# One row chunk of an expert's down product in rounded parts, with a new order of work around it

## The chip, the cores and the metric

The kernel runs on one core of a Trainium2 chip. The metric is the device time of one execution in microseconds (us), from the first to the last instruction and a little around it. An engine here is TensorE (PE in the rows; PEld is its weight load), VectorE (DVE), ScalarE (ACT), GpSimd (POOL) or SyncE (SP, which issues most DMAs).

## The reference

One decoder layer over 512 tokens of 1024 features: a mixer (recurrence and attention), then a mixture of 64 experts plus a shared one, then a gated input embedding (PLE), then a final norm. The change lies in the experts. Cut to that:

```python
# 64 experts, 8 chosen per token; D_MODEL = 1024, D_EXPERT = 256
def expert_block(xb, e):                      # xb: up to 128 tokens of one expert
    return (silu(xb @ w1[e]) * (xb @ w3[e])) @ w2[e]
y_routed = segment_sum(ybuf[dest] * w_sorted, t_sorted)
h = h + y_routed + y_shared
h = h + sigmoid(rms_norm(h) @ w_pg) * (p @ w_pp)      # PLE
```

## The kernel before

After the mixer, a routing stage decides which tokens go to which expert. Then come 66 expert steps (STEPS: 64 experts and two more for experts with more than 128 tokens). Each engine runs its own program, written as `turn(e, s)`, and the engines meet at semaphores. The first four turns and the last six are written out, those between stand in a loop of four turns per iteration. Every program is in order, so what stands behind a waiting instruction waits too.

A step has this course. GpSimd gathers up to 128 token rows. TensorE transposes them (L1994), ScalarE copies them rounded (`tx`, L875: the high part), VectorE subtracts to get the low part (`x_lo`, L1373). The weights W1 and W3 of the expert (1 MB each, the "up" matrices) come by DMA into `RU`; ScalarE rounds them into `uh` in two halves (`split_up`, L887) and VectorE makes the low parts `ul` (`split_up_lo`, L1380). The upward product (`up`, L2007 to L2009) is three rounded matmuls per chunk: high by low, high by high, low by high. A rounded operand has the type fp32r; an f32 matmul takes two passes on TensorE. Then ScalarE takes the sigmoid (`sig`, L909), VectorE multiplies twice (`act_mul`, L1387 and L1389, giving silu of one half times the other), TensorE transposes the hidden rows (`hidden_T`, L2017), ScalarE copies them (`hidden_evac`, L915), and the down product (`down`, L2029) multiplies them with W2 (1 MB in `WD`): two halves of 512 columns, in each two f32 matmuls, one for each chunk of 128 hidden features. ScalarE evacuates the first half (`down_evac`, L923), VectorE the second (L1396), and GpSimd scatters the rows to memory.

TensorE's turn e holds: transposes for step e+1, index sums for step e+3, hidden transposes for step e-1, the upward product of step e, the down product of step e-1. Weights are double buffered. SP refills an up buffer for step e+3 (L595) when the low parts of step e+1 are done, and the down buffer for step e+1 (L601) when the down product of step e-1 is done; in its turn the up refill stands first.

At the end SP issues the first half of the PLE gate matrix (`load_gate(0)`, L622, 2 MB) into the place of an up buffer, in the iteration of the last step but one, ahead of the last down refill, and then the second half. ScalarE rounds four parts of the first half (L927) ahead of the last sigmoid, and VectorE makes their low parts (`gate_low`, L1503) ahead of the last gated product. After all rows are scattered, SP loads 16 planes of expert results (L659) which VectorE sums (L1568, L1569). The gain of the final norm (`gain_f`, L619) is loaded as the last steps begin.

Of the kernel before, what the change touches and what calls it, by code (L numbers as in the profile page):

```python
# [73 lines left out]
def build_layer(nc, x, p, positions, ln_mix, w_in, conv_w, conv_b, w_a, b_a, w_i, b_i, rg_lambda,  # L74
# [3 lines left out]
    with ctx:  # L78
# [42 lines left out]
        with ExitStack() as after_attention:  # L121
            WS = after_attention.enter_context(nc.sbuf_tensor("WS", [P, 10240], F32R))
        with ExitStack() as not_in_loop:
            WK = not_in_loop.enter_context(nc.sbuf_tensor("WK", [P, 16384], F32))
# [67 lines left out]
        onehot = lk(2, NT * P // 2)  # L192
        SL = lk(NT, NE)
# [68 lines left out]
        spt = sb("spt", [P, 4, RC])  # L262
        lqk = sb("lqk", [P, 4, HALF])
# [110 lines left out]
        tx_lo = sem("tx_lo")  # L374
        pool_ready = sem("pool_ready")
# [9 lines left out]
        ht_step = sem("ht_step")  # L385
# [4 lines left out]
        y_evac_a = sem("y_evac_a")  # L390
        y_evac_v = sem("y_evac_v")
# [122 lines left out]
        def _(eng):  # L514
# [104 lines left out]
            eng.dma_start(gain_f, ln_f.to_broadcast([P, D])).then_inc(gain_f_in, 16)  # L619
# [4 lines left out]
            for e in range(NE - U, STEPS - 1):  # L624
                if e + 3 < STEPS:
# [4 lines left out]
                refill_dn(expert_of[e + 1], (e + 1) % 2, e + 1)  # L630
# [24 lines left out]
            for n in range(NT * PAIRS):  # L655
                t, g = divmod(n, PAIRS)
                if n >= RING:
# [9 lines left out]
        def _(eng):  # L667
# [237 lines left out]
            def sig(e, s):  # L905
# [3 lines left out]
                act.activation(sgb[:, s % 2, :], PS[:, s % 2, 0:F], ACT.Sigmoid).then_inc(sg_done, 1)  # L909

            def hidden_evac(e, s):
# [3 lines left out]
                act.activation(hTe[:, s % 2], PS[:, 4, 0:F].rearrange("p (c n) -> p c n", n=P), ACT.Copy).then_inc(ht_evac, 1)  # L915

            def down_evac(e, s):
                eng.wait_ge(dn_full, HALVES * e + 1)
# [4 lines left out]
                act.activation(yb[:, s % 2, 0:BANK], PS[:, 6, :], ACT.Copy, scale=wgt[:, s:s + 1]).then_inc(y_evac_a, 1)  # L923
# [37 lines left out]
            def pair(i):  # L961
                for j in range(2):
                    e = i * 2 + (NE + j)
                    split_up(e, j, extra=True)
                    for stage in (tx, sig, hidden_evac, down_evac):
                        stage(e, j)

            extra_steps(eng, pair, lambda steps: eng.wait_ge(y_evac_a, steps), lambda: eng.sem_inc(experts_done_a, 1))


# [68 lines left out]
        def _(eng):  # L1039
# [313 lines left out]
            def dest(e, s, extra=False):  # L1353

                eng.wait_ge(ix_done, 2 * e + 2)
                if extra:

                    eng.wait_ge(y_evac_a, e - 1)
                    eng.wait_ge(y_evac_v, e - 1)
                    eng.wait_ge(scattered[s % 2], scatters_before(e, s))  # L1360
                elif not isinstance(e, int) or e >= U:

                    eng.wait_ge(y_evac_a, e - (U - 1))
                    eng.wait_ge(y_evac_v, e - (U - 1))
# [11 lines left out]
            def split_up_lo(e, s, extra=False):  # L1376
                w = 1 if extra else s % 2
                for g in range(2):
# [4 lines left out]
            def act_mul(e, s):  # L1383
# [3 lines left out]
                v.tensor_tensor(hb[:, s % 2, :], sgb[:, s % 2, :], PS[:, s % 2, 0:F], ALU.mult).then_inc(ht_step, 1)  # L1387
                eng.wait_ge(ht_step, e + 1)
                v.tensor_tensor(hb[:, s % 2, :], hb[:, s % 2, :], PS[:, s % 2, F:2 * F], ALU.mult).then_inc(h_done, 1)  # L1389

            def down_evac(e, s):
                eng.wait_ge(dn_full, HALVES * e + 2)
# [775 lines left out]
```

## Time and profile before

| | us |
|---|---|
| median of three runs | 1092.32 |
| lowest, highest | 1086.59, 1092.48 |
| the profiled execution | 1087.24 |
| its span (first to last instruction) | 1085.6 |

| engine | busy us | share of the span |
|---|---|---|
| TensorE matmuls | 1015.3 | 94% |
| VectorE | 810.6 | 75% |
| ScalarE | 582.3 | 54% |
| GpSimd | 151.9 | 14% |

The mean granted clock of TensorE is 0.978 of full speed. Busy time is an average over stages with different limits: the expert loop runs from about 320 to 1005 us, so what a change in it is worth is read from windows inside it, from the timeline of one turn, and from the places at which the loop begins and ends.

### The profile page before, as it was taken

The page shows a single profiled execution, that of the slowest core. Times are in us where ns is not written, and L with a number is a line of the kernel's source. Part 1 is how long each engine was busy: PE and PEld are TensorE (multiplying, and loading weights), DVE is VectorE, ACT ScalarE, POOL GpSimd, SP SyncE. Part 2 cuts the span into 40 slices and gives each one's busy share as a digit, 9 for nine tenths or more (in the row PEclk, how much of TensorE's full clock was granted, in tenths as well). Part 3 has the DMA queues.
Part 4 walks back from the last instruction along what each step waited for, and adds up shares of the span by engine and source line. Part 5 has one row for each costly group of instructions (what it writes and reads, how often), then busy time and mean ns, then how long its engine had stood idle before and what let it go on. Part 6 is the DMA issues. An engine that isn't in the chain of part 4 may idle for free.

```text
span 1085.6 us, 14856 instructions
## 1 busy us (share of the span) xinstructions
PE 1015.3 (94%) x4502; PEld 731.6 (67%) x4503; DVE 810.6 (75%) x1374; ACT 582.3 (54%) x813; POOL 151.9 (14%) x159
## 2 busy tenths in 40 slices
PE   5999677799988999999999999999999999999796
PEld 4887346687446667767777777777777777775475
DVE  6637867573768778778778787787787787776897
ACT  5325975412134556556556556556556566564556
POOL 1000001000011212112112112122122123111000
PEclk9999988699998999999999999999999999999999
DMA  7322010514137899999999999898888899998871
GB/s 222 134 78 78 20 59 1 205 48 187 45 108 281 336 357 371 359 358 373 352 362 364 346 355 357 344 351 346 335 342 347 336 365 370 380 415 321 326 295 78
DMA packets 69521, 290.60 MB, mean 268 GB/s; under 512 B 22384, under 2 KB 22896, under 8 KB 43376
## 3 DMA queue, kind: packets, MB, share of 16 engines
q1 hardware_dynamic: 50192, 255.54, 61.5%
q0 software_dynamic: 19008, 33.60, 8.2%
q10 hardware_dynamic: 288, 1.05, 0.3%
q8 instruction: 18, 0.29, 0.1%
q14 instruction: 15, 0.12, 0.0%
HBM read 286.97 MB, written 38.80 MB: 300 GB/s over the span
## 4 chain that ended last, share of the span: by engine, by line
PE 77%; DVE 14%; ACT 4%; DMA 3%; issue 2%; DVEq 0%; SPq 0%; ACTq 0%
PE PS L2029 19%; PE PS L2007 10%; PE PS L2009 10%; PE PS L2008 10%; PE PS L1994 5%; PE PS L1759 4%; PE PS L1760 4%; PE PS L1761 4%; PE PS L2017 2%; DVE ul L1380 2%; PE PS L2097 1%; DVE wl L1062 1%; DMA TL<-in_w_ple_gate_dram 1%; DMA RU<-in_w_dram 1%; PE PS L1904 1%
## 5 line engine op out<-in xcount | busy, mean ns | idle before, releaser
L1380 DVE TENSOR_TENSOR ul<-RU,uh 128x2048 fp32r<-128x2048 f32 x132 | 296.6, 2288 | 46.1 <-ACT uh L887 46.1
L887 ACT ACTIVATE uh<-RU 128x2048 fp32r<-128x2048 f32 x132 | 246.1, 1925 | 3.4 <-issue 2.4
L2029 PE MATMUL PS<-WD,WK 128*128 128x512 f32 x528 | 237.4, 592 | 0.5 <-ACT WK L915 0.5
L2007 PE MATMUL PS<-ul,xgh 128*128 128x512 f32 x528 | 213.3, 404 | 0.0
L2009 PE MATMUL PS<-uh,xgl 128*128 128x512 f32 x528 | 207.3, 393 | 0.0
L2008 PE MATMUL PS<-uh,xgh 128*128 128x512 f32 x528 | 206.3, 391 | 0.0
L2029 PEld LDWEIGHTS PS<-WD,WK 128*128 128x128 f32 x528 | 99.7, 189 | 101.0 <-issue 95.3
L1687 POOL DMA_INDIRECT routed<-WK,ixd x66 | 68.2, 1033 | 519.2 <-DVE WK L1396 501.1
L875 ACT ACTIVATE xgh<-PS 128x512 fp32r<-128x512 f32 x132 | 71.7, 596 | 94.9 <-PE PS L1994 94.9
L1396 DVE TENSOR_SCALAR WK<-PS,wgt 128x512 f32<-128x512 f32 x66 | 49.6, 751 | 87.8 <-PE PS L2029 87.8
L2009 PEld LDWEIGHTS PS<-uh,xgl 128*128 128x128 f32 x528 | 99.6, 189 | 22.3
L2008 PEld LDWEIGHTS PS<-uh,xgh 128*128 128x128 f32 x528 | 100.0, 189 | 19.3
L2007 PEld LDWEIGHTS PS<-ul,xgh 128*128 128x128 f32 x528 | 100.4, 190 | 18.5
L923 ACT ACTIVATE WK<-PS,wgt 128x512 f32<-128x512 f32 x66 | 45.4, 687 | 90.0 <-PE PS L2029 87.4
L1994 PEld LDWEIGHTS PS<-ident,WK 128*128 128x128 f32 x528 | 68.6, 190 | 33.4 <-issue 30.6
L1373 DVE TENSOR_TENSOR xgl<-PS,xgh 128x512 fp32r<-128x512 f32 x132 | 84.4, 681 | 1.1 <-ACT xgh L875 1.0
L1679 POOL DMA_INDIRECT WK<-hf_rows,ixg x66 | 68.4, 1036 | 93.4 <-issue 59.9
L909 ACT ACTIVATE WK<-PS 128x256 f32<-128x256 f32 x66 | 25.3, 384 | 91.0 <-PE PS L2009 91.0
L1994 PE MATMUL PS<-ident,WK 128*128 128x128 f32 x528 | 69.4, 274 | 1.6 <-DVE xtab L1528 0.8
L1759 PE MATMUL PS<-wl,ah 128*128 128x512 f32 x136 | 55.2, 406 | 2.9 <-DVE wl L1062 2.9
L1760 PE MATMUL PS<-wh,ah 128*128 128x512 f32 x136 | 53.7, 395 | 0.0
L1761 PE MATMUL PS<-wh,al 128*128 128x512 f32 x136 | 53.7, 395 | 0.0
(276 smaller groups left out, 1335.5 us busy)
## 6 DMA issues: line engine op xcount, KB each, us to landing
RU<-in_w_dram SPq DMA_DIRECT2D x132, 1024.0 KB, 8.2
WD<-in_w_dram SPq DMA_DIRECT2D x66, 1024.0 KB, 12.3
TL<-routed SPq DMA_DIRECT2D x16, 1024.0 KB, 11.7
wraw<-in_w_in_dram SPq DMA_DIRECT2D x20, 512.0 KB, 5.1
wraw<-in_w_out_dram SPq DMA_DIRECT2D x8, 512.0 KB, 3.3
TL<-in_w_ple_gate_dram SPq DMA_DIRECT2D x2, 2048.0 KB, 12.3
h<-in_x_dram SPq DMA_DIRECT2D x4, 512.0 KB, 7.1
swu<-in_ws_dram SPq DMA_DIRECT2D x2, 1024.0 KB, 5.9
```

Source lines behind the costliest of these rows:

```text
L875: act.activation(xgh[:, s % 2, 4 * j:4 * j + 4, :], PS[:, 2 + j, :].rearrange("p (c n) -> p c n", n=P), ACT.Copy).then_inc(tx_evac, 1)
L887: act.activation(up_half(uh[w][:, :], g), up_half(RU[:, w, :], g), ACT.Copy).then_inc(up_hi, 1)
L1373: v.tensor_tensor(xgl[:, s % 2, 4 * j:4 * j + 4, :], PS[:, 2 + j, :].rearrange("p (c n) -> p c n", n=P), xgh[:, s % 2, 4 * j:4 * j + 4, :] ...
L1380: v.tensor_tensor(up_half(ul[w][:, :], g), up_half(RU[:, w, :], g), up_half(uh[w][:, :], g), ALU.subtract).then_inc(up_lo, 1)
L1759: pe.matmul(PS[:, bank, :], ahi, blo, start=(q == 0 and n == 0), stop=False)
L1760: pe.matmul(PS[:, bank, :], ahi, bhi, start=False, stop=False)
L1761: mm = pe.matmul(PS[:, bank, :], alo, bhi, start=False, stop=end)
L1994: mm = pe.transpose(PS[:, 2 + j, c * P:(c + 1) * P], xg[:, s % 2, :].rearrange("p (q c) -> p c q", c=KC)[:, 4 * j + c, :], ident[:, :])
L2007: pe.matmul(up_bank(s % 2), xh, up_cols(ul[w][:, :], c), start=(c == 0), stop=False)
L2008: pe.matmul(up_bank(s % 2), xh, up_cols(uh[w][:, :], c), start=False, stop=False)
L2009: mm = pe.matmul(up_bank(s % 2), xl, up_cols(uh[w][:, :], c), start=False, stop=(c == KC - 1))
L2029: mm = pe.matmul(PS[:, 6 + n, :], hTe[:, s % 2, c, :], wdn[w][:, c, n * BANK:(n + 1) * BANK], start=(c == 0), stop=(c == FC - 1))
```

## The change

Of the two chunks of the down product, the first is now computed from rounded parts: high hidden by low weights, high by high, low by high. The second chunk stays f32 and comes first in each half. This needs new operations: ScalarE rounds 1024 columns of W2 (`split_dn`) and copies the hidden chunks in two instructions; VectorE makes low parts of both (`split_dn_lo`, `hidden_low`). ScalarE now evacuates both halves of the down product. The activation is Silu, and the gated product is one multiplication, which stands between the two halves of `split_up_lo`. In SP's program the down refill stands ahead of the up refill in all three places, and the load of `gain_f` moves behind the first six planes. Cut to its core:

```diff
@@ SyncE
             for e in range(1, U):
+                refill_dn(e + 1, (e + 1) % 2, e + 1)
                 refill_up(e + 3, (e + 3) % 2, e + 3)
-                refill_dn(e + 1, (e + 1) % 2, e + 1)
             with eng.Fori(1, NE // U - 1) as i:
                 for s in range(U):
                     e_up = eng.snap(i * U + (s + 3))
                     e_dn = eng.snap(i * U + (s + 1))
+                    refill_dn(e_dn, (s + 1) % 2, e_dn)
                     refill_up(e_up, (s + 3) % 2, e_up)
-                    refill_dn(e_dn, (s + 1) % 2, e_dn)
...
-            eng.dma_start(gain_f, ln_f.to_broadcast([P, D])).then_inc(gain_f_in, 16)
...
             for e in range(NE - U, STEPS - 1):
+                refill_dn(expert_of[e + 1], (e + 1) % 2, e + 1)
                 if e + 3 < STEPS:
                     refill_up(expert_of[e + 3], (e + 3) % 2, e + 3)
                 if e == STEPS - 2:
                     eng.wait_ge(up_lo, 2 * (STEPS - 1))
                     load_gate(0)
-                refill_dn(expert_of[e + 1], (e + 1) % 2, e + 1)
...
+                if n == RING:
+                    eng.dma_start(gain_f, ln_f.to_broadcast([P, D])).then_inc(gain_f_in, 16)
@@ ScalarE
-                act.activation(sgb[:, s % 2, :], PS[:, s % 2, 0:F], ACT.Sigmoid).then_inc(sg_done, 1)
+                act.activation(sgb[:, s % 2, :], PS[:, s % 2, 0:F], ACT.Silu).then_inc(sg_done, 1)
+
+            def split_dn(e, s, extra=False):
+                w = 1 if extra else s % 2
+                eng.wait_ge(dn_in[w], landed(e, s, extra))
...
+                act.activation(dn_first_hi[w], wdn[w][:, 0, :], ACT.Copy).then_inc(dn_hi, 1)
...
-                act.activation(hTe[:, s % 2], PS[:, 4, 0:F].rearrange("p (c n) -> p c n", n=P), ACT.Copy).then_inc(ht_evac, 1)
+                act.activation(hid_hi[s % 2], PS[:, 4, 0:P], ACT.Copy).then_inc(ht_evac, 1)
+                act.activation(hTe[:, s % 2, 1, :], PS[:, 4, P:2 * P], ACT.Copy).then_inc(ht_evac, 1)
...
-                act.activation(yb[:, s % 2, 0:BANK], PS[:, 6, :], ACT.Copy, scale=wgt[:, s:s + 1]).then_inc(y_evac_a, 1)
+                for n, half_out in enumerate((y_evac0, y_evac1)):
+                    eng.wait_ge(dn_full, HALVES * e + n + 1)
+                    act.activation(yb[:, s % 2, n * BANK:(n + 1) * BANK], PS[:, 6 + n, :], ACT.Copy, scale=wgt[:, s:s + 1]).then_inc(half_out, 1)
...
                 if not first:
                     hidden_evac(e - 1, (s - 1) % U)
+                    split_dn(e - 1, (s - 1) % U)
...
+            split_dn(STEPS - 1, (STEPS - 1) % U)
             hidden_evac(STEPS - 1, (STEPS - 1) % U)
             down_evac(STEPS - 1, (STEPS - 1) % U)
@@ VectorE
-                v.tensor_tensor(hb[:, s % 2, :], sgb[:, s % 2, :], PS[:, s % 2, 0:F], ALU.mult).then_inc(ht_step, 1)
-                eng.wait_ge(ht_step, e + 1)
-                v.tensor_tensor(hb[:, s % 2, :], hb[:, s % 2, :], PS[:, s % 2, F:2 * F], ALU.mult).then_inc(h_done, 1)
-
-            def down_evac(e, s):
...
-                v.tensor_scalar(yb[:, s % 2, BANK:D], PS[:, 7, :], wgt[:, s:s + 1], None, ALU.mult).then_inc(y_evac_v, 1)
+                v.tensor_tensor(hb[:, s % 2, :], sgb[:, s % 2, :], PS[:, s % 2, F:2 * F], ALU.mult).then_inc(h_done, 1)
+
+            def hidden_low(e, s):
+                eng.wait_ge(ht_evac, 2 * e + 2)
+                v.tensor_tensor(hid_lo[:, s % 2, :], PS[:, 4, 0:P], hid_hi[s % 2], ALU.subtract).then_inc(ht_lo, 1)
+
+            def split_dn_lo(e, s, extra=False):
+                w = 1 if extra else s % 2
+                eng.wait_ge(dn_hi, e + 1)
+                v.tensor_tensor(dn_first_lo[w], wdn[w][:, 0, :], dn_first_hi[w], ALU.subtract).then_inc(dn_lo, 1)
...
                     x_lo(e + 1, (s + 1) % U)
-                    split_up_lo(e + 1, (s + 1) % U)
+                if not first:
+                    hidden_low(e - 1, (s - 1) % U)
+                    split_dn_lo(e - 1, (s - 1) % U)
+                if left > 1:
+                    split_up_lo(e + 1, (s + 1) % U, halves=(0,))
                 if left == 1:
                     for c in range(4):
                         gate_low(c)
                 act_mul(e, s)
-                if not first:
-                    down_evac(e - 1, (s - 1) % U)
+                if left > 1:
+                    split_up_lo(e + 1, (s + 1) % U, halves=(1,))
                 dest(e, s)
@@ TensorE
-                    eng.wait_ge(ht_evac, e)
+                    eng.wait_ge(ht_evac, 2 * e)
+                    eng.wait_ge(ht_lo, e)
...
                 for n in range(HALVES):
                     if not isinstance(e, int) or e >= 1:
-                        eng.wait_ge((y_evac_a, y_evac_v)[n], e)
-                    for c in range(FC):
-                        mm = pe.matmul(PS[:, 6 + n, :], hTe[:, s % 2, c, :], wdn[w][:, c, n * BANK:(n + 1) * BANK],
-                                       start=(c == 0), stop=(c == FC - 1))
+                        eng.wait_ge((y_evac0, y_evac1)[n], e)
+                    cols_ = slice(n * BANK, (n + 1) * BANK)
+                    pe.matmul(PS[:, 6 + n, :], hTe[:, s % 2, 1, :], wdn[w][:, 1, cols_], start=True, stop=False)
+                    if n == 0:
+                        eng.wait_ge(dn_lo, e + 1)
+                        eng.wait_ge(ht_lo, e + 1)
+                    pe.matmul(PS[:, 6 + n, :], hid_hi[s % 2], dn_first_lo[w][:, cols_], start=False, stop=False)
+                    pe.matmul(PS[:, 6 + n, :], hid_hi[s % 2], dn_first_hi[w][:, cols_], start=False, stop=False)
+                    mm = pe.matmul(PS[:, 6 + n, :], hid_lo[:, s % 2, :], dn_first_hi[w][:, cols_], start=False, stop=True)
                     mm.then_inc(dn_full, 1)
```

The rest of the diff places the new tiles over memory that is free at that time, renames the evacuation's semaphores, and gives the extra steps (of which this input has none beyond the two) the same order.

## Rows read from the trace of the kernel before

**Rows 1.** The page's chain that ended last: shares of the span by engine.

```profile
PE 77%; DVE 14%; ACT 4%; DMA 3%; issue 2%; DVEq 0%; SPq 0%; ACTq 0%
```

**Rows 2.** Windows: span, busy us (instructions) PE, PEld, DVE, ACT, POOL; clock, DMA share, GB/s.

```profile
320.00:340.00 20.00, 15.71 (x73) 13.08 (x74) 18.20 (x40) 10.14 (x10) 1.98 (x2) 0.83 0.76 289
...
420.00:480.00 60.00, 60.00 (x271) 42.80 (x271) 47.85 (x70) 34.89 (x42) 11.18 (x11) 1.00 0.95 363
...
940.00:960.00 20.00, 20.00 (x92) 14.18 (x90) 16.14 (x24) 11.61 (x14) 4.06 (x4) 1.00 1.01 406
```

**Rows 3.** Timeline, one turn: start us, us, engine, line, operation, out<-in, count.

```profile
602.23 0.47 PE L2007 MATMUL PS<-ul,xgh 128*128 128x512 f32 x1
...
602.55 0.39 PE L2008 MATMUL PS<-uh,xgh 128*128 128x512 f32 x1
...
607.80 3.59 PE L2029 MATMUL PS<-WD,WK 128*128 128x512 f32 x8
...
611.23 1.05 PE L1994 MATMUL PS<-ident,WK 128*128 128x128 f32 x8
```

**Rows 4.** The page's groups: shapes, count | busy us, mean ns | idle before, releaser.

```profile
L1380 DVE TENSOR_TENSOR ul<-RU,uh 128x2048 fp32r<-128x2048 f32 x132 | 296.6, 2288 | 46.1 <-ACT uh L887 46.1
L887 ACT ACTIVATE uh<-RU 128x2048 fp32r<-128x2048 f32 x132 | 246.1, 1925 | 3.4 <-issue 2.4
...
L1396 DVE TENSOR_SCALAR WK<-PS,wgt 128x512 f32<-128x512 f32 x66 | 49.6, 751 | 87.8 <-PE PS L2029 87.8
...
L923 ACT ACTIVATE WK<-PS,wgt 128x512 f32<-128x512 f32 x66 | 45.4, 687 | 90.0 <-PE PS L2029 87.4
```

**Rows 5.** Groups of ScalarE over the span: a table load.

```profile
L1006 ACT ACT_TABLE_LOAD x5 | 6.4, 1283 | 2.5 <-DVE rstd L1582 2.4
```

**Rows 6.** DMA landing: L595 and L601 in 620 to 640; L595 in 740 to 760.

```profile
DMA to landing us min/median/max: 8.0/9.7/11.4
...
DMA to landing us min/median/max: 13.3/13.4/13.4
...
DMA to landing us min/median/max: 4.7/5.8/6.8
```

**Rows 7.** Timeline where the expert loop begins.

```profile
326.73 4.49 DVE L1380 TENSOR_TENSOR ul<-RU,uh 128x2048 fp32r<-128x2048 f32 x2
...
331.13 0.42 DVE L1387 TENSOR_TENSOR WK<-WK,PS 128x256 f32<-128x256 f32 x1
...
332.06 0.70 PE L2017 MATMUL PS<-ident,WK 128*128 128x128 f32 x2 [4.04 <-DVE WK L1389]
332.41 0.77 PE L2007 MATMUL PS<-ul,xgh 128*128 128x512 f32 x1
...
336.82 0.59 PE L2008 MATMUL PS<-uh,xgh 128*128 128x512 f32 x1
```

**Rows 8.** Last steps: the chain's DMA row, the timeline, and landing of L622.

```profile
980.48 12.12 DMA TL<-in_w_ple_gate_dram
...
990.14 0.33 SPq L601 DMA_DIRECT2D WD<-in_w_dram  x1
...
990.52 1.21 SPq L622 DMA_DIRECT2D TL<-in_w_ple_gate_dram  x1
...
992.70 4.27 ACT L927 ACTIVATE TS<-TL,gain_p 128x1024 fp32r<-128x1024 f32 x4 [1.94 <-DMA TL<-in_w_ple_gate_dram]
...
993.89 4.88 DVE L1503 SCALAR_TENSOR_TENSOR TS<-TL,gain_p,TS 128x1024 fp32r<-128x1024 f32 x4 [2.81 <-ACT TS L927]
...
998.68 0.41 DVE L1387 TENSOR_TENSOR WK<-WK,PS 128x256 f32<-128x256 f32 x1
...
DMA to landing us min/median/max: 12.1/12.3/12.4
```

More of the change, by code:

```diff
@@ L122, in build_layer @@
             WS = after_attention.enter_context(nc.sbuf_tensor("WS", [P, 10240], F32R))
+        with ExitStack() as rounded_in_loop:
+            LS = rounded_in_loop.enter_context(nc.sbuf_tensor("LS", [P, 9216], F32R))
         with ExitStack() as not_in_loop:
@@ L192, in build_layer @@
         onehot = lk(2, NT * P // 2)
+        hid_hi = [LS[:, 3072 + s * FC * P:3072 + s * FC * P + P] for s in range(2)]
+        dn_first_hi = [LS[:, 7168 + s * D:7168 + (s + 1) * D] for s in range(2)]
+        dn_first_lo = [TS[:, 6 * UPW + s * DNW:6 * UPW + s * DNW + D] for s in range(2)]
         SL = lk(NT, NE)
@@ L262, in build_layer @@
         spt = sb("spt", [P, 4, RC])
+        with ExitStack() as after_mixer:
+            hid_lo = after_mixer.enter_context(nc.sbuf_tensor("hid_lo", [P, 2, P], F32R))
         lqk = sb("lqk", [P, 4, HALF])
@@ L374, in build_layer @@
         tx_lo = sem("tx_lo")
+        dn_hi = sem("dn_hi")
+        dn_lo = sem("dn_lo")
+        ht_lo = sem("ht_lo")
         pool_ready = sem("pool_ready")
@@ L389, in build_layer @@
         dn_full = sem("dn_full")
-        y_evac_a = sem("y_evac_a")
-        y_evac_v = sem("y_evac_v")
+        y_evac0 = sem("y_evac0")
+        y_evac1 = sem("y_evac1")
         scattered = [sem("scattered0"), sem("scattered1")]
@@ L908, in sig @@
                     eng.wait_ge(h_done, e - 1)
-                act.activation(sgb[:, s % 2, :], PS[:, s % 2, 0:F], ACT.Sigmoid).then_inc(sg_done, 1)
+                act.activation(sgb[:, s % 2, :], PS[:, s % 2, 0:F], ACT.Silu).then_inc(sg_done, 1)
+            def split_dn(e, s, extra=False):
+                w = 1 if extra else s % 2
+                eng.wait_ge(dn_in[w], landed(e, s, extra))
+                if extra:
+                    eng.wait_ge(dn_full, HALVES * e)
+                elif not isinstance(e, int) or e >= 2:
+                    eng.wait_ge(dn_full, HALVES * (e - 1))
+                act.activation(dn_first_hi[w], wdn[w][:, 0, :], ACT.Copy).then_inc(dn_hi, 1)
             def hidden_evac(e, s):
@@ L964, in pair @@
                     split_up(e, j, extra=True)
-                    for stage in (tx, sig, hidden_evac, down_evac):
-                        stage(e, j)
-            extra_steps(eng, pair, lambda steps: eng.wait_ge(y_evac_a, steps), lambda: eng.sem_inc(experts_done_a, 1))
+                    tx(e, j)
+                    sig(e, j)
+                    hidden_evac(e, j)
+                    split_dn(e, j, extra=True)
+                    down_evac(e, j)
+            extra_steps(eng, pair, lambda steps: eng.wait_ge(y_evac1, steps), lambda: eng.sem_inc(experts_done_a, 1))
             eng.wait_ge(experts_done_t, 1)
@@ L1374, in x_lo, with split_up_lo @@
                                     xgh[:, s % 2, 4 * j:4 * j + 4, :], ALU.subtract).then_inc(tx_lo, 1)
-            def split_up_lo(e, s, extra=False):
+            def split_up_lo(e, s, extra=False, halves=range(2)):
                 w = 1 if extra else s % 2
-                for g in range(2):
+                for g in halves:
                     eng.wait_ge(up_hi, 2 * e + g + 1)
@@ L1537, in _ @@
                 turn(e, e % U, left=STEPS - e, listed=listed)
-            down_evac(STEPS - 1, (STEPS - 1) % U)
+            split_dn_lo(STEPS - 1, (STEPS - 1) % U)
+            hidden_low(STEPS - 1, (STEPS - 1) % U)
             def pair(i):
@@ L1553, in pair @@
                     dest(step, j, extra=True)
-                    down_evac(step, j)
-            extra_steps(eng, pair, lambda steps: eng.wait_ge(y_evac_v, steps), lambda: eng.sem_inc(experts_done_v, 1))
+                    hidden_low(step, j)
+                    split_dn_lo(step, j, extra=True)
+            extra_steps(eng, pair, lambda steps: eng.wait_ge(ht_lo, steps), lambda: eng.sem_inc(experts_done_v, 1))
             eng.wait_ge(experts_done_t, 1)
@@ L1683, in scatter @@
             def scatter(e, s):
-                eng.wait_ge(y_evac_a, e + 1)
-                eng.wait_ge(y_evac_v, e + 1)
+                eng.wait_ge(y_evac0, e + 1)
+                eng.wait_ge(y_evac1, e + 1)
                 eng.sem_inc(pool_ready, 1)
```

16 lines of the change are left out of this document (5 added, 11 removed).

## The prediction

> **What bounds the kernel now.** I read the chain that ended last first: 77% of it is TensorE [rows 1]. The expert loop is most of the span, so next came busy time by stage. In a stretch of 60 us inside the loop TensorE is busy for all 60, VectorE for 47.85, ScalarE for 34.89, and the DMA engines for 0.95 at 363 GB/s [rows 2]. The reader is to see that TensorE sets the pace there, and that DMA is the nearest competitor, not VectorE.
>
> The timeline of one turn gives the pieces [rows 3]. The upward product runs from 602.23 to 607.80 (5.57 us), the downward one from 607.80 to 611.23, where the next turn's transposes begin: 3.43 us for 8 passes, 0.429 each (an f32 matmul is two passes). Before 602.23 the turn has about 1.23 us of transposes and index sums, so it lasts about 10.23 us. From 602.55 to 607.80 lie 23 rounded matmuls: 0.228 each.
>
> Then I looked for places where TensorE is not busy, since what happens there doesn't scale with the turn. There are two. At the loop's entry it idles 4.04 us and then runs matmuls at half rate until about 337 [rows 7]: ten spacings from 332.41 to 336.82 make 0.441 each, 2.1 us more than at 0.228 (the mean granted clock from 320 to 340 is 0.83 [rows 2]: for that time the lower of the two levels, 1.2 instead of 2.4 GHz). At the exit the last step's gated product waits for the parts of the PLE gate matrix [rows 8]: its load is issued at 980.48 and takes 12.12 us; the high parts begin at 992.70 (4.27 us), the low parts at 993.89 (4.88 us, to 998.77), and the product stands right behind them at 998.68. There is no slack in that.
>
> **The change part by part.** All against the profiled time of 1087.24 (span 1085.6). The three runs shown have 1092.32 as median and 1086.59 as lowest; the profile is like the lowest one, so I subtract the sum from the median and keep the 5 us in mind for the range.
>
> *The product itself.* Each half loses one f32 matmul (2 x 0.429 = 0.857) and gets three rounded ones (3 x 0.228 = 0.684). Two halves: 2 x 0.173 = 0.346 us less per turn; the down product goes from 3.43 to 3.08. Not in the trace: a switch from f32 to rounded matmuls in mid-product, twice per turn. The nearest row is the first rounded matmul of the upward product, after f32 transposes: 0.32 to its successor instead of 0.228 [rows 3], so 0.09 each. Bounds: 0 to 0.18 per turn. I take 0, because that row follows short transposes of 128 columns, which don't cover a weight load of their length, whereas here a pass of 0.429 stands ahead. The Trainium skill (TensorE: Matmul & The Clock Gate, section "Architectural detail: the array is 16× 32×32, not 1× 128×128") says TensorE can pull weight loads ahead of matmuls in flight; by it the switch costs 0, by the row 0.09, and no row here shows the very pair.
> With 64 down products ahead of the last turn: 64 x 0.346 = **-22.1 us** (at the other bound 64 x 0.162 = -10.4).
>
> *VectorE and ScalarE in the loop.* Per turn of 10.23, VectorE has 47.85/60 x 10.23 = 8.16 us, ScalarE 5.95. VectorE loses the second evacuation (0.75) and one product (0.41); it gets the low part of 1024 columns, half of the 2048-column subtraction (2.288/2 = 1.15), and a 128-column one from PSUM, at most 0.41 as for 256 columns, say 0.3 [rows 4]: 8.4. ScalarE gets the evacuation (0.69), the 1024-column split (1.925/2 = 0.96, at most 1.07 as a gate part, 4.27/4) and a second small evacuation (between 0.1 and 0.39, say 0.2): 7.8. Both stay under the new turn of 10.23 - 0.35 = 9.89, so I cost them at nothing; the cover is TensorE's turn, and without it each us per turn would cost 64.
>
> But order matters too, as both engines run in order. From the turn's start: ScalarE finishes the previous second half near 0.9, then two token evacuations to 2.0, hidden ones to 2.5, the down split to 3.5, the up split (2 x 1.9) to 7.2, the activation to 7.6. VectorE: low part of the down rows to 4.7 (down needs it at 6.80 + 0.86 = 7.7), first half of the up low parts to 7.7, product to 8.1, second half to 10.4. The next upward product needs the first half at 9.89 + 1.23 = 11.1, the second 2.8 later, and the product is needed at 10.9. Every new wait of TensorE (behind it stand the rest of down and all of the next turn) is met about 3 us early. Silu instead of Sigmoid: one table load of 1283 ns [rows 5] once at the entry, in ScalarE's wait for the first upward product; if it came each turn, ScalarE would reach 9.1, still under 9.89.
>
> *SP's queue.* The down load moves ahead of the up loads, and both are released near the turn's end: down by the last down product, up by the second half of low parts, some 2 us later than now. Three MB are then queued at once and the last must land before the up split, 12.4 us later. In the busiest stretches the up loads land after 8.0 to 11.4 us and the down load after 13.4, now the last of the three; in a light one 4.7 to 6.8 [rows 6]. From the light one, a fixed part of about 2 us and 0.95 x 10.23 = 9.7 of transfers give 11 us after the last issue: about 1 us of slack. Bounds: 0, and a turn held at 9.9 to 10.2 (a rival). I take 0.
>
> *Entry.* The first gated product no longer waits for both halves of the low parts (326.73, 4.49 us): it follows the first, at 329.0 instead of 331.13, and is one instruction, so the hidden transposes start near 329.5 instead of 332.06: -2.5. If the shorter idle doesn't drop the clock, another -2.1. I take half of that: **-3.6 us** (bounds -2.5, -4.6).
>
> *Exit.* Here the reorder costs. In the iteration of the last turn but one, SP issued the first half of the gate matrix (2 MB) and then waited for a down product to refill the last down matrix (980.48; 990.14, [rows 8]). Now that refill, with its wait, stands ahead; the gate load goes out behind it, a turn later, at 990.52 on the old time scale, where the second half stands today. Loads there take 12.1 to 12.4 us, so it lands near 1002.9 instead of 992.6: +10.3 for the high parts, the low parts, and the product behind them. From that: -0.4 for the single product, -0.35 for the shorter down product, +0.2 for the second hidden evacuation (the last down split fits in beside the low gate parts): **+9.7 us**. TensorE now idles some 11 us ahead of the last step; after 4.04 idle it ran at half rate for 4.5 us [rows 7], so the last down product (3.08) takes 5 to 6: **+2.0 us** (bounds 0, 3.1).
>
> *The final gain* (0.5 MB) moves behind six plane loads: 0.52 MB / 406 GB/s [rows 2] = 1.3 us if the planes wait for DMA, else 0: **+0.5**.
>
> Sum: -22.1 - 3.6 + 9.7 + 2.0 + 0.5 = **-13.5 us**: profiled 1073.7, median 1092.3 - 13.5 = **1078.8**.
>
> **The rivals.**
> B, the late gate load is hidden after all (it lands in well under 12 us with nothing beside it, or the last step's delay is absorbed by the tail): +11.7 falls away, 1067. For it: the DMA engines have less to do then. Against: both gate loads took 12 us, and the product already waited for the first.
> D, the switch of formats costs 0.09 twice a turn: +11.8, 1090.6. For it: the one such row. Against: what precedes that row.
> C, the other side: transfers set the turn. At 363 GB/s a turn moves 363 x 10.23 = 3.7 MB; if that rate is the ceiling for this mix, the turn stays 10.23, the loop gives nothing and the exit still costs: -13.5 + 22.1 = +8.6, 1101. It decides once the loop saves less than 8.6/64 = 0.13 us per turn. For it: a DMA share of 0.95. Against: 406 GB/s between 940 and 960 [rows 2], with bigger loads beside the same traffic. The Trainium skill (DMA: Bandwidth & Descriptors, section "Specifications") gives about 358 GB/s of HBM per core, which would mean no shorter turn at all; both rows here are above it, so the trace does not agree.
>
> **How the numbers follow.** My forecast (A) 0.62, B 0.12, D 0.15, C 0.11. About 1% (10.9 us, limit 1081.4) is what a measurement here can tell from no change. A spans 1073 to 1085 by its bounds and the 5 us between runs, three quarters of it under the limit. Faster: 0.46 + 0.12 = 0.58. Same: 0.16 + 0.14 + 0.05 = 0.35. Slower (half of C and a little of D): 0.07. The range of 8 in 10 takes in A, most of B and of D, and leaves out C: 1066 to 1091.
>
> **What would show it.** Right: turns of 9.89 us with TensorE busy throughout; six rounded matmuls at 0.228 in each down product; no ScalarE wait on an up load; about 10 us idle on TensorE ahead of the last step, with ScalarE waiting for the gate load. Wrong: first rounded matmuls of a half spaced 0.32 (D); ScalarE waiting for RU loads inside the loop (C); a gate load that lands within 8 us (B).

## The result, and the profile after

| | us |
|---|---|
| before, median of 20 runs | 1090.92 (1086.30 to 1094.58) |
| after, median of 20 runs | 1086.92 (1082.93 to 1088.13) |
| ratio | 0.9965, interval 0.9951 to 0.9978 |
| the profiled execution after (its span) | 1087.28 (1085.7) |

The median falls by 4.0 us; the forecast was 13.5. The two profiled spans, 1085.6 and 1085.7, are the same: executions of one kernel differ by some 8 us, and the profile of before was one of its quick ones. So the two traces have to explain why nothing was gained.

The page's chain that ended last, by engine and by line, answers to [rows 1]:

```profile
PE 43%; DMA 23%; DVE 15%; issue 10%; ACT 8%; SPq 1%; DVEq 0%; POOLq 0%; ACTq 0%
DMA RU<-in_w_dram 15%; DMA routed<-WK,ixd 5%; PE PS L2039 4%; PE PS L2041 4%; PE PS L2040 4%; PE PS L2062 4%; PE PS L1791 4%; PE PS L1792 4%; PE PS L1793 4%; DVE ul L1406 4%; ACT uh L897 3%; DMA TL<-routed 2%; PE PS L2026 2%; PE PS L2068 1%; PE PS L2067 1%
```

TensorE fell from 77% to 43%, and the loads of the up matrices (RU), which were 1% of the chain before, are its largest line. The windows of after (columns as in [rows 2]):

```profile
320.00:340.00 20.00, 17.84 (x93) 14.32 (x93) 19.28 (x42) 14.21 (x17) 1.98 (x2) 1.00 0.74 290
420.00:480.00 60.00, 59.37 (x287) 45.96 (x287) 48.69 (x72) 43.04 (x59) 15.98 (x12) 1.00 0.97 372
540.00:600.00 60.00, 58.80 (x286) 45.68 (x285) 49.55 (x73) 43.98 (x61) 15.89 (x12) 1.00 0.97 362
...
940.00:960.00 20.00, 15.49 (x72) 11.57 (x72) 11.58 (x15) 13.08 (x17) 2.66 (x2) 0.95 1.02 419
...
980.00:1000.00 20.00, 10.97 (x42) 7.47 (x41) 8.94 (x14) 9.05 (x14) 1.95 (x2) 0.80 0.70 284
```

At the entry the clock stays at 1.00 (0.83 in before). Inside the loop TensorE is no longer busy all the time, and in two stretches near the exit it stands for 4.5 and 9 of 20 us.

The gated product runs once per turn on VectorE (L1387 before, L1413 after), so its start times cut the span into stages. These rows of after's timeline are turns 1, 3, 9, 59 and 66:

```profile
329.69 0.41 DVE L1413 TENSOR_TENSOR WK<-WK,PS 128x256 f32<-128x256 f32 x1
...
346.53 0.42 DVE L1413 TENSOR_TENSOR WK<-WK,PS 128x256 f32<-128x256 f32 x1
...
410.33 0.41 DVE L1413 TENSOR_TENSOR WK<-WK,PS 128x256 f32<-128x256 f32 x1
...
913.08 0.41 DVE L1413 TENSOR_TENSOR WK<-WK,PS 128x256 f32<-128x256 f32 x1
...
997.33 0.41 DVE L1413 TENSOR_TENSOR WK<-WK,PS 128x256 f32<-128x256 f32 x1
```

The same turns of before are at 331.13 and 998.68 [rows 7, 8], and at 351.91, 414.91 and 926.32. Against this the prediction's own terms, put to their stages:

| stage | before | after | change | predicted |
|---|---|---|---|---|
| to turn 3 | 351.91 | 346.53 | -5.4 | -3.6 - 2 x 0.35 = -4.3 |
| turns 3 to 9 | 63.00 | 63.80 | +0.8 | -2.1 |
| turns 9 to 59 | 511.41 (10.228 each) | 502.75 (10.055) | -8.7 | -17.3 |
| turns 59 to 66 | 72.36 | 84.25 | +11.9 | -2.4 + 9.7 = +7.3 |
| turn 66 to the end | 86.92 | 88.37 | +1.5 | +2.0 + 0.5 = +2.5 |

Two stages miss: the loop, by 11.5 us in its two rows, and the approach to the exit, by 4.6. A stage is read from one execution of each kernel. That of before took 3.7 us less than its median (1087.24 and 1090.92), so as much of the changes in the table may belong to that one execution. The timeline of after around one turn (against [rows 3]):

```profile
604.45 0.91 SPq L604 DMA_DIRECT2D RU<-in_w_dram  x2
...
607.42 3.71 ACT L897 ACTIVATE uh<-RU 128x2048 fp32r<-128x2048 f32 x2 [2.52 <-issue]
...
608.50 1.02 PE L2062 MATMUL PS<-WD,WK 128*128 128x512 f32 x2
...
610.06 1.02 PE L2062 MATMUL PS<-WD,WK 128*128 128x512 f32 x2
...
611.58 0.41 DVE L1413 TENSOR_TENSOR WK<-WK,PS 128x256 f32<-128x256 f32 x1
...
611.62 1.05 PE L2026 MATMUL PS<-ident,WK 128*128 128x128 f32 x8
...
614.37 0.93 SPq L604 DMA_DIRECT2D RU<-in_w_dram  x2
...
617.82 3.72 ACT L897 ACTIVATE uh<-RU 128x2048 fp32r<-128x2048 f32 x2 [2.99 <-issue]
```

The down product is as costed: a half takes 608.50 to 610.06, 1.56 us, where 0.857 + 0.684 = 1.54 was worked out. The reader is to look at ScalarE: before each split of an up matrix (L897) it waits 2.5 to 3 us. The timeline names no releaser for most of these waits, but the landing of the loads does. For the two loads issued at 604.4 and 604.9:

```profile
DMA to landing us min/median/max: 10.2/11.5/12.9
```

The later one landed 12.9 us after its issue, at 617.8, and the split that reads it starts at 617.82. So an up load issued at 604.45 is used 13.37 us later, as soon as it is there. From use to the next issue into the same buffer are 6.95 us (607.42 to 614.37: two high halves, the low halves and the product between them). Together 20.32, and without waiting the buffer would come round every two turns, 2 x 9.92 = 19.84. The sum by itself shows nothing, since issue to next issue always comes to about two turns; that no gap is left between landing and use shows that the load sets the pace. The chain holds the same cycle. The groups show what waits over the whole run (against [rows 4], where the split waited 3.4 us in all):

```profile
L1406 DVE TENSOR_TENSOR ul<-RU,uh 128x2048 fp32r<-128x2048 f32 x132 | 302.0, 2288 | 110.4 <-ACT uh L897 110.4
L897 ACT ACTIVATE uh<-RU 128x2048 fp32r<-128x2048 f32 x132 | 245.3, 1907 | 154.3 <-issue 149.4
```

Near the exit two loads are late. Rows of after's timeline; the second answers to the gate load of [rows 8]:

```profile
936.62 0.80 SPq L604 DMA_DIRECT2D RU<-in_w_dram  x2
...
954.43 3.71 ACT L897 ACTIVATE uh<-RU 128x2048 fp32r<-128x2048 f32 x2 [4.88 <-DMA RU<-in_w_dram]
...
991.36 4.26 ACT L948 ACTIVATE TS<-TL,gain_p 128x1024 fp32r<-128x1024 f32 x4 [8.88 <-DMA TL<-in_w_ple_gate_dram]
...
997.80 0.70 PE L2050 MATMUL PS<-ident,WK 128*128 128x128 f32 x2 [8.50 <-DVE WK L1413]
```

### The profile page after: what moved, and what is told of

Read it like the earlier page. It is cut to its first block, busy times and chain, and to the rows that moved or that the text cites. A ratio compares the mean times of both kernels' runs of the same rounds, so it can differ in the third digit from the quotient of the medians.

```text
span 1085.7 us, 15383 instructions
## 1 busy us (share of the span) xinstructions
PE 1001.0 (92%) x4634; PEld 761.0 (70%) x4635; DVE 821.1 (76%) x1374; ACT 677.1 (62%) x1012; POOL 180.6 (17%) x159
## 4 chain that ended last, share of the span: by engine, by line
PE 43%; DMA 23%; DVE 15%; issue 10%; ACT 8%; SPq 1%; DVEq 0%; POOLq 0%; ACTq 0%
DMA RU<-in_w_dram 15%; DMA routed<-WK,ixd 5%; PE PS L2039 4%; PE PS L2041 4%; PE PS L2040 4%; PE PS L2062 4%; PE PS L1791 4%; PE PS L1792 4%; PE PS L1793 4%; DVE ul L1406 4%; ACT uh L897 3%; DMA TL<-routed 2%; PE PS L2026 2%; PE PS L2068 1%; PE PS L2067 1%
## 5 line engine op out<-in xcount | busy, mean ns | idle before, releaser
L1406 DVE TENSOR_TENSOR ul<-RU,uh 128x2048 fp32r<-128x2048 f32 x132 | 302.0, 2288 | 110.4 <-ACT uh L897 110.4
L897 ACT ACTIVATE uh<-RU 128x2048 fp32r<-128x2048 f32 x132 | 245.3, 1907 | 154.3 <-issue 149.4
L1719 POOL DMA_INDIRECT routed<-WK,ixd x66 | 97.9, 1483 | 454.7 <-ACT WK L944 446.3
L2062 PE MATMUL PS<-WD,WK 128*128 128x512 f32 x264 | 135.7, 595 | 0.5 <-ACT WK L935 0.5
L2040 PEld LDWEIGHTS PS<-uh,xgh 128*128 128x128 f32 x528 | 100.0, 189 | 19.4
L2066 PE MATMUL PS<-TS,LS 128*128 128x512 f32 x132 | 105.9, 802 | 0.0
L944 ACT ACTIVATE WK<-PS,wgt 128x512 f32<-128x512 f32 x132 | 85.5, 684 | 19.8 <-PE PS L2068 19.7
L1422 DVE TENSOR_TENSOR TS<-WD,LS 128x1024 fp32r<-128x1024 f32 x66 | 80.3, 1217 | 1.9 <-ACT LS L928 1.8
L928 ACT ACTIVATE LS<-WD 128x1024 fp32r<-128x1024 f32 x66 | 72.5, 1098 | 1.7 <-DMA WD<-in_w_dram 1.7
L2062 PEld LDWEIGHTS PS<-WD,WK 128*128 128x128 f32 x264 | 49.8, 189 | 12.3 <-ACT WK L935 0.9
```

Of the source, the lines that this page charges most:

```text
L897: act.activation(up_half(uh[w][:, :], g), up_half(RU[:, w, :], g), ACT.Copy).then_inc(up_hi, 1)
L944: act.activation(yb[:, s % 2, n * BANK:(n + 1) * BANK], PS[:, 6 + n, :], ACT.Copy, scale=wgt[:, s:s + 1]).then_inc(half_out, 1)
L1406: v.tensor_tensor(up_half(ul[w][:, :], g), up_half(RU[:, w, :], g), up_half(uh[w][:, :], g), ALU.subtract).then_inc(up_lo, 1)
L1719: g.indirect_dma_start(routed, bass.IndirectOffsetOnAxis(ap=ixd[:, s:s + 1], axis=0), yb[:, s % 2, :], None, bounds_check=CHOICES - 1, oob ...
L2040: pe.matmul(up_bank(s % 2), xh, up_cols(uh[w][:, :], c), start=False, stop=False)
L2062: pe.matmul(PS[:, 6 + n, :], hTe[:, s % 2, 1, :], wdn[w][:, 1, cols_], start=True, stop=False)
```

## The experiments

All ratios are against the kernel before, run beside them on the same chip. What each did to the stages is read in the same way as above, from the products' start times in its profiled execution. The code of after, e2, e3 and e6 is the same up to turn 59; their rows differ by up to 1.1 us in turns 3 to 9 and by 0.03 us a turn from 9 to 59, so smaller differences between single executions say nothing.

| kernel | ratio, interval | turns 1 to 3 | 3 to 9 | 9 to 59, each | 59 to 66 |
|---|---|---|---|---|---|
| before | 1 | 20.78 | 63.00 | 10.228 | 72.36 |
| after | 0.9965 (0.9951 to 0.9978) | 16.84 | 63.80 | 10.055 | 84.25 |
| e1: after, up refill first again | 1.0195 (1.0163 to 1.0228) | 16.84 | 66.60 | 10.704 | 75.55 |
| e2: after, gate load first again | 0.9871 (0.9851 to 0.9891) | 16.84 | 62.67 | 10.054 | 74.54 |
| e3: after, PLE loads late | 0.9908 (0.9889 to 0.9927) | 16.85 | 63.05 | 10.082 | 77.95 |
| e4: after, half of the up loads | 0.9842 (0.9816 to 0.9869) | 16.84 | 60.93 | 9.925 | 78.80 |
| e5: before, down refill first | 1.0283 (1.0263 to 1.0303) | 20.02 | 67.57 | 10.481 | 87.60 |
| e6: e2 and e3 together | 0.9866 (0.9849 to 0.9882) | 16.84 | 63.52 | 10.063 | 72.65 |
| e7: e6, half of the up refill ahead | 1.0090 (1.0073 to 1.0107) | 16.84 | 62.19 | 10.364 | 77.31 |
| e8: before, product between halves | 1.0021 (1.0006 to 1.0036) | 17.14 | 63.17 | 10.225 | 79.30 |
| e9: after, product behind halves | 1.0061 (1.0030 to 1.0092) | 19.10 | 62.67 | 10.164 | 82.73 |
| e10: e6, down refill by chunk | 0.9830 (0.9796 to 0.9864) | 16.84 | 61.55 | 9.981 | 75.90 |
| e11: e7's halves in the old place | 0.9919 (0.9893 to 0.9945) | 16.84 | 62.16 | 10.134 | 76.40 |
| e12: e10, PLE loads last | 0.9829 (0.9804 to 0.9854) | 16.84 | 61.39 | 10.003 | 70.49 |

**The order of SP's queue: e1 and e5.** e1 is the changed kernel with SP's old order in all three places; e5 is the kernel before with the new order alone.

```diff
+                    refill_up(e_up, (s + 3) % 2, e_up)       # e1, and the reverse of it in e5
                     refill_dn(e_dn, (s + 1) % 2, e_dn)
-                    refill_up(e_up, (s + 3) % 2, e_up)
```

> The changed kernel with the up refills ahead of the down refill again, in all three places (the gate load with them stands ahead of the last down refill again). Theory T (three costs of SP's order: up loads that come late in the loop, 8.6 us; the PLE loads ahead of them at the loop's exit, 6.4; the gate load a turn later, 9.3): the gate cost goes, the exit cost goes in part; in the loop the down load is now the last of the three and lands about when ScalarE wants to split it, so 0 to 8 us come back. 1066 to 1076 against about 1091 before (ratio 0.977 to 0.986). Rival R (the loop's waits are ScalarE's own load and not the order): only the gate cost goes, 1078 (0.988). Rival S (down first is needed, the wait only moves to the down split and grows): 1082 or more (0.992 or more).

> The kernel before with one part of the change alone: the down refill ahead of the up refill in SP's three places (so also ahead of the gate load). Theory T: in this kernel the circle up refill, landing, split, low parts, next refill takes about 12 + 0.9 + 6.5 = 19.4 us against two turns of 10.23, so the loop keeps its turn; the exit costs 9 for the gate load and 0 to 6 for the late up loads: 1101 to 1107 against 1092 (ratio 1.008 to 1.014). Rival (the order alone makes the loop wait): 1115 or more (1.021).

Both are slower than either kernel; for e1 the slow outcome held (.992 or more), by a loss far larger than that bound, and for e5 the rival (the order alone makes the loop wait). e1 has the gain at the exit (84.25 to 75.55) and loses far more in the loop. ScalarE's waits of e1 in 420 to 900 (engine, line, releaser: total us, times, longest):

```profile
ACT LS L928 <- DMA WD<-in_w_dram: 137.5, 45, 6.4
```

The new split of the down matrix (`split_dn`) reads it early in the turn, where before only TensorE did, at the turn's end. Behind two up loads it lands too late for that, and ScalarE, in order, holds the up split behind it. In e5, where no split reads the down matrix, its new place only delays the up loads. Timeline of e5:

```profile
609.45 0.81 SPq L595 DMA_DIRECT2D RU<-in_w_dram  x2
...
621.99 3.72 ACT L887 ACTIVATE uh<-RU 128x2048 fp32r<-128x2048 f32 x2 [1.09 <-DMA RU<-in_w_dram]
...
630.11 0.81 SPq L595 DMA_DIRECT2D RU<-in_w_dram  x2
```

Issue to use 12.54 us, use to next issue 8.12: 20.66 for two turns of 10.23. The median landing of up loads in 420 to 900 rose from 8.2 us (before) to 11.3 (e5); with the rounded product it is 8.4 in the old order (e1) and 11.3 in the new (after). So the order costs up loads about 3 us in either kernel, and the rounded product as built here loses more without it.

**The two late loads at the exit: e2 and e3, e6, e12.**

```diff
+                if e == STEPS - 2:                             # e2: ahead of the last refill_dn
+                    eng.wait_ge(up_lo, 2 * (STEPS - 1))
+                    load_gate(0)
                 refill_dn(expert_of[e + 1], (e + 1) % 2, e + 1)
...
+                if e == NE - 2:                                # e3: behind the last refill_up
+                    eng.dma_start(wpp, ...)                    # until now ahead of these steps
+                    eng.dma_start(prow, ...)
```

> The changed kernel with one move: in the last iteration of SP's written-out steps the gate load stands ahead of the last down refill again; everything else as changed. Theory T: the 8.9 us that ScalarE waits for the gate load ahead of the last step shrink to about 1, and TensorE stays at its full clock there: 9 us less than the changed kernel, 1078 against about 1091 before (0.988). Rival: the last down load, now behind 2 MB, comes late instead and takes the place of the gate load: 3 us less at most, 1084 (0.994).

> The changed kernel with the two PLE loads (1.5 MB) moved behind the last up refill instead of ahead of the last but three. Theory T: the up load that takes 17.4 us and stops TensorE for 4 us (and its clock after that) comes in 12; 5 to 6 us less than the changed kernel, 1081 against about 1091 (0.991). Rival: the loop's up loads are late there anyway, and the last turns wait as those before them do: 2 us less at most, 1085 (0.9945).

> The changed kernel with both moves of the last two runs: the gate load ahead of the last down refill, and the PLE loads behind the last up refill. Theory T: the two costs lie at different places and add up: 0.9965 - 0.0094 - 0.0057 = 0.981, about 1071.8 against 1092. Rival (the gate load now queues behind the PLE loads, or one stall hides the other): 0.985 to 0.987, 1076 to 1078.

e2 and e3 came out as expected. The gate load's place is worth 9.7 us between turns 59 and 66 (84.25 to 74.54), the place of the two PLE loads (1.5 MB) 6.3 (to 77.95). Together they give 11.6, not 16: for e6 the rival held, that one hides part of the other. DMA issues between 955 and 1010 (line, count, KB, median us to landing), first of e2, then of e6:

```profile
TL<-in_w_ple_gate_dram SPq DMA_DIRECT2D x2, 2048.0 KB, 10.8
```

```profile
TL<-in_w_ple_gate_dram SPq DMA_DIRECT2D x2, 2048.0 KB, 15.0
```

In e6 the PLE loads stand ahead of the gate loads and make those late instead. e12, built on e10 below, puts them behind both gate loads:

> As e10 (down refills by chunk, gate load first), but the two PLE loads (1.5 MB) stand behind the second gate load instead of behind the last up refill, so ahead of neither gate load. In e10 the first gate load landed 17.2 us after its issue, behind them, and the last product stood 16.6 us after the one before (967.10 to 983.73), where e2, with nothing ahead of its gate load, had 10.6. Theory 1: loads ahead in SP's queue are what makes the gate load late; the last turn falls to 10 to 11 us, the stretch from turn 59 to turn 66 from 75.9 to about 70, ratio .976 to .979. Rival: the PLE loads are now what is late; TensorE's transposes of the PLE rows, taken up about 3 us behind the last down product, wait for them, and the gain is given back: ratio .981 or more.

The stage came out as theory 1 has it, 70.49, the shortest of all. The ratio did not: 0.9829 against e10's 0.9830, with intervals 0.005 and 0.007 wide. The rival's wait is there, in e12's timeline:

```profile
985.78 1.86 PE L2141 MATMUL PS<-ident,WK 128*128 128x128 f32 x8 [2.47 <-DMA WK<-in_p_dram]
```

But it doesn't show the gain given back: from turn 66 to the end e12's profiled execution took 87.86 us and e10's 89.27. Why the ratios are alike is not settled; the two were run on different chips, and e10's profiled execution took 1074.72 us where its median is 1072.02.

**What holds the loop: e4.** Each up refill loads four of eight chunks (the other four keep old weights); nothing else changes.

```diff
-    eng.dma_start(by_matrix(RU[:, s, :])[:, w, :].rearrange("p (c f) -> p c f", c=KC), src[w])...
+    eng.dma_start(by_matrix(RU[:, s, :])[:, w, :].rearrange("p (c f) -> p c f", c=KC)[:, 0:KC // 2], src[w][:, 0:KC // 2])...
```

> The changed kernel with each up refill of the steps from the third on loading only the first four chunks of both matrices (1 MB instead of 2 per step; the other half keeps what an earlier expert left, so those products use the wrong weights). Theory T: no engine waits for an up load, every turn takes 9.92 us, and the loads at the exit are no longer late; the gate cost stays: 1070 to 1074 against about 1091 (0.981 to 0.985). Rival R (ScalarE and VectorE in order are what holds the loop, and the trace puts it down to loads only by neighbourhood): turns stay at a mean of 10.07, 1085 (0.994).

As expected. Window of e4:

```profile
420.00:480.00 60.00, 60.00 (x293) 46.61 (x292) 52.33 (x76) 45.77 (x61) 12.15 (x12) 1.00 0.72 263
```

TensorE is busy throughout and the turn is 9.925. That is what the new product is worth with nothing in its way: 10.228 - 9.925 = 0.303 us a turn. In after, the up loads take back 0.13 of it. But e4 takes away both bytes and lateness.

**Bytes or lateness: e10, and what e7 and e11 add.** e10 moves every byte and shortens what stands ahead of the up loads: chunk 0 of the down matrix, which nothing reads once its low part is made, is refilled right then, chunk 1 after the up refill. Two things come with it: the down loads are half as large each, and the low part of the down matrix has one buffer instead of two, so VectorE waits for the down product before to make it.

```diff
+                    refill_dn0(e_dn, (s + 1) % 2, e_dn)     # chunk 0, waits for dn_lo
                     refill_up(e_up, (s + 3) % 2, e_up)
+                    refill_dn(e_dn, (s + 1) % 2, e_dn)      # chunk 1, waits for dn_full
```

> As e6 (gate load first, PLE loads late), and each down refill is split: chunk 0, which only the high and low parts of the split read, is loaded again as soon as its low part is made; chunk 1 is loaded behind the up refill. The bytes are the same, so 0.5 MB less stands ahead of each up refill and another 0.5 MB is asked for 4 us earlier. Theory 1 (what stands ahead of the up refill makes it late): up loads land about 1.4 us sooner, the loop runs at 9.92 to 9.95 us a turn, the ratio is .978 to .982. Rival A (the queue is full whatever the order, so bytes set the loop): ratio as e6, .985 to .989. Rival B (halved packets cost more than the order gives, as e7 may show): .99 or more, with a lower rate at the same share of busy queue.

The loop falls to 9.981, and from 480 to 900 TensorE is busy for all of every window. Window of e10:

```profile
480.00:540.00 60.00, 60.00 (x291) 46.39 (x290) 50.93 (x75) 46.30 (x63) 13.49 (x12) 1.00 0.96 378
```

No such window here moved more bytes per second (e3 and e12 have one of 378, too), and TensorE is never short of work in it: after, with 362 to 372, was not held by bytes alone. The ratio lies just above theory 1's range, and its interval reaches into rival A's. The turns speak for theory 1: e10 wins back 0.082 us a turn (9.981 instead of e6's 10.063) and e12, with the same loop, 0.060, out of 0.138 (e4 has 9.925). That is four to six tenths; what holds the rest stays open. The sooner landing that theory 1 counts on was small: from issue to use an up load took 13.1 us on average in e6 and 12.9 in e10 (420 to 900), 0.3 less and not 1.4. ScalarE's waits before the up split fell by half (e6, then e10, in 420 to 900):

```profile
ACT uh L898 <- issue: 114.5, 48, 3.1
```

```profile
ACT uh L911 <- issue: 57.5, 39, 2.8
```

e7 tries the same from the other side: each up refill in halves, the first issued ahead of the down refill. e11 keeps those halves but issues both in the old place.

```diff
+                    refill_up(e_up, (s + 3) % 2, e_up, (0,))   # e7; e11 issues both halves below
                     refill_dn(e_dn, (s + 1) % 2, e_dn)
-                    refill_up(e_up, (s + 3) % 2, e_up)
+                    refill_up(e_up, (s + 3) % 2, e_up, (1,))
```

> The run before (gate first, PLE loads late) with the up refill cut in two: the first four chunks of W1 and W3 are refilled as soon as their own low parts are done, ahead of the down refill, and ScalarE waits for each half by itself. The bytes are the same. Theory T (the loop is held by the circle from one up refill over its landing to the next): half of the bytes are released about 2.7 us earlier, the waits of ScalarE for up loads go, all turns take 9.92: 6 to 8 us less than the run before, 1064 to 1066 (0.974 to 0.976). Rival C (the transfers are at their capacity at a share of 0.97, and when they are issued makes no difference): 2 us less at most, 1070 (0.979).

> As e7 (each up refill in two halves per matrix, packets half as long, ScalarE waits for each half by itself), but both halves are issued behind the down refill and after both low halves, as in e6. It tells what made e7 slow. If it was the half up load issued ahead of the down refill, which made the down load land late: ratio as e6 or a little less, .983 to .988, since the high part of half 0 can start before half 1 has landed. If it was the packets of half the length (lower rate at the same busy share): ratio 1.000 to 1.010, mean turn 10.2 or more.

e7 missed both expectations, and its waits say why: half an up load ahead of the down load makes the down load late, as in e1.

```profile
ACT LS L939 <- DMA WD<-in_w_dram: 108.2, 47, 3.7
```

e11 lies between its two: the order is worth most of the loss (1.0090 to 0.9919), the halving itself the rest (0.9866 to 0.9919).

**The place of the gated product: e8 and e9.** e8 is the kernel before with Silu and its one multiplication between the halves; e9 the changed kernel with the multiplication behind both halves from the second turn on.

```diff
-                    split_up_lo(e + 1, (s + 1) % U, halves=(0,))                    # e9
+                    split_up_lo(e + 1, (s + 1) % U, halves=(0,) if first else (0, 1))
...
                 act_mul(e, s)
-                if left > 1:
+                if first:
                     split_up_lo(e + 1, (s + 1) % U, halves=(1,))
```

> The kernel before with one part of the change alone: Silu, one multiplication, and that between the two halves of the up low parts. Theory T: the first turn's hidden transposes come 2.5 us earlier and TensorE keeps its full clock there, 4.5 to 5 us less; in the loop nothing changes (TensorE was busy throughout): 1087 against 1092 (0.9955). Rival (the delayed second half makes the up loads late in the loop here too): 1092 or more (1.000).

> The changed kernel, but from the second turn on VectorE forms the gated product after both halves of the low parts instead of between them (the first turn keeps the new order). Theory 1 (the loop is held by the two-turn cycle of an up load: issue, landing of 11 to 13 us, high halves, low halves, next issue): the refill is issued 0.3 to 0.4 us earlier because the product (0.42 us) no longer stands before the second half; the cycle of 19.8 us falls below two turns of 9.92, the loop's mean turn falls from 10.05 toward 9.92 and the ratio to .989 to .993. Rival (the product is now what is late): with up loads as late as they are the product ends behind both halves, about 1.7 us after TensorE would take up the hidden transposes; TensorE waits there each turn, the turn is 10.1 or more and the ratio .998 or more.

e8 takes 3.6 us off the entry (20.78 to 17.14), changes nothing in the loop (10.225), and loses more than that at the exit (72.36 to 79.30). So the ratio is the rival's, 1.000 or more, but the late up load is one at the exit and none in the loop. Its timeline there:

```profile
944.93 1.30 SPq L595 DMA_DIRECT2D RU<-in_w_dram  x2
...
963.89 3.71 ACT L887 ACTIVATE uh<-RU 128x2048 fp32r<-128x2048 f32 x2 [7.02 <-issue]
```

This up load, too, was issued behind the PLE loads, some 4 us earlier than its like in before, and was in use 19.0 us after its issue, where that one took 14.6 (948.72 to 963.36). Why was not tried, and up to 3.7 us of the loss may belong to the quick execution of before. e9's rival held: ScalarE's waits before the up split fall as theory 1 has it (from 119.1 to 41.4 us in 420 to 900), but with the loads as late as they are, the product behind both halves comes late for the hidden transposes, though not in each turn. TensorE's waits of e9 in 420 to 900 (after had 3.7 us, 9 times):

```profile
PE PS L2050 <- DVE WK L1413: 8.1, 14, 1.2
```

So the 0.42 us that the product between the halves adds to the two-turn cycle is less than what its place there saves.

## Why the prediction missed

The time, 1086.92, lies in the range; the forecast was 8 us short, and the ratio within 1% of no change. That it lies in the range is luck: the forecast's own part ended at 1085, and what reaches above it was there for rival D, which fell. By its own steps:

- **The product itself (-0.346 a turn): right in kind; an eighth of it did not come.** e4 has 0.303; over 64 turns -19.4 instead of -22.1. The switch of formats cost at most 0.02 per half, not 0.09, so rival D falls. The Trainium skill (TensorE: Matmul & The Clock Gate, section "Architectural detail: the array is 16× 32×32, not 1× 128×128") has TensorE pull weight loads ahead; the trace agrees to within that 0.02.
- **SP's queue (taken at 0): the step that failed.** "About 1 us of slack" set one landing of 11 us against a window of 12.4 (its parts, 2 and 9.7, make 11.7, so 0.7 of slack). The median landing in after was 11.3, as estimated; but the split needs the later load of two, in the slower turns too (12.9 us from its own issue and 13.37 from the first in the turn above), and lateness does not end with its turn. The low parts that wait for this load release the next load into the same buffer, so landing plus reading have to fit into two turns. In the turns shown they took 20.3 against 19.84. On average that costs 50 x 0.13 = 6.5 us between turns 9 and 59, and 1.7 to 2.9 between 3 and 9 (62.67 to 63.80 in the four kernels with this code; e4: 60.93).
- **Rival C in its strict form fell**, as 363 GB/s is no ceiling (378 in e10). Its sign, ScalarE waiting for RU loads, did appear; with the same bytes in another order e10 and e12 took back about half of what it costs, so the order makes that part, and the bytes may make the rest.
- **VectorE's and ScalarE's order (nothing).** That "every new wait of TensorE" is met about 3 us early holds only with weights in time (e4). The early read of the down matrix is what makes the old order in SP's queue lose still more (e1), and so brings the cost above.
- **Entry (-3.6): right in kind, and 1.2 too small.** To turn 3 it is -5.4, of which two down products make 0.6; the -4.8 that is left lies just beyond the bound of -4.6. The hidden transposes start at 330.16 after 1.38 us idle, not 4.04 [rows 7], and the clock holds at 1.00; half of that gain had been counted. e8 shows that the gated product does it, as one instruction between the halves.
- **Exit, the gate load (+9.7): right.** e2 undoes it alone and gets 9.7 back. Rival B falls. After 8.50 us of idling the last down product runs slowly (its first f32 matmul, L2062 at 999.04, takes 2.07 us instead of 1.02, at a granted clock of 0.50 from 999 to 1002, the lower level). With `gain_f` the rest of the span grew 1.5 instead of 2.5; it is no shorter in e2 (89.52 us against 88.37), so it doesn't tell the two terms apart.
- **Exit, the PLE loads: not named.** The same up refill stood behind them before, too, and was late then (rows of before; PLE loads issued from 940.64 on):

```profile
948.72 0.80 SPq L595 DMA_DIRECT2D RU<-in_w_dram  x2
...
963.36 3.71 ACT L887 ACTIVATE uh<-RU 128x2048 fp32r<-128x2048 f32 x2 [2.36 <-issue]
```

  That is 14.6 us from issue to use. Now `refill_dn` stands between as well, and the up load issued at 936.62 was in use at 954.43, 17.8 us later; e3, without the PLE loads ahead, has 13.0 there (937.74 to 950.77) and gives 6.3 us back. The Trainium skill (DMA: Bandwidth & Descriptors, section "🔬 Queues, rings and completion order") says that each DMA engine consumes a queue's descriptors in order. e3 and e6 agree: the up load comes sooner without these 1.5 MB ahead of it, and the gate load behind them later (15.0 us instead of 10.8).

## What to carry to other kernels

Where weights are double buffered, check the cycle and not the window: issue to the later landing, plus landing to the last read that frees the buffer, against the turns in which the buffer comes round; take the slow landings, since a late one delays its successor. An edit that reads a buffer earlier in the turn also changes which load must come first, and the load that gives way pays. When a load changes place in a queue, list everything that it now stands behind, one-off loads at the ends too, and free buffers in pieces (e10) before splitting loads ahead of others (e7).

The best kernels here, e10 and e12, are 1.7% faster than before and about 1.4% faster than after; neither can be told from the other.

## What the runs showed of the hardware

Halving the up loads made the DMA engines busier per byte; halving the down loads did not. The hardware queue in 420 to 900 (packets, MB, share of 16 engines' time) of e6, e11 and e10:

```profile
q1 hardware_dynamic: 20726, 150.91, 83.1%
```

```profile
q1 hardware_dynamic: 34308, 149.99, 86.8%
```

```profile
q1 hardware_dynamic: 27784, 151.65, 82.5%
```

Per MB that is 0.551%, 0.579% and 0.544% of the stretch. The other traces agree: 0.573% (e7) and 0.576% (e4, which loads half) where the up loads are halved, 0.545% in e12 with halved down loads, and 0.539% to 0.555% in the rest. Both edits halve the run that a packet carries (there are 13,600 and 7,100 packets more than in e6), so its length alone is not the cause, and what is stays open.
